# A hybrid decoder layer on eight cores: bounded gathers, folded squares, first tiles by chunk, and residual adds on GpSimd

## The chip, the cores and the metric

One Trainium2 chip; the program runs on all 8 cores, each with its own 512-token tiles and no exchange between cores. The metric is device time in microseconds of the slowest core, as the median of the runs.

## What is computed

One layer on x of 2 x 8192 x 1024 (float32), with products in bf16:

```
x = x + 0.5 * rms_norm(swiglu(rms_norm(x, ffn1_pre_g), ffn1_w_gu, ffn1_w_down), ffn1_post_g)
y = hybrid_mixer(rms_norm(x, mix_pre_g), w_in, conv_w, ..., w_o)
x = x + rms_norm(y, mix_post_g)
x = x + 0.5 * rms_norm(swiglu(rms_norm(x, ffn2_pre_g), ffn2_w_gu, ffn2_w_down), ffn2_post_g)

rms_norm(x, g) = x * rsqrt(mean(x * x) + 1e-6) * g
swiglu(x)      = (silu(gate) * up) @ w_down,   gate, up = split(x @ w_gu),   inner width 2816
```

The mixer has an RG-LRU recurrence over the sequence (512 channels, a convolution of width 4, two block-diagonal gates, a scan) and sliding-window attention (8 heads, window 128); their outputs are normed, joined and multiplied by w_o.

## The kernel before

**Tiles and steps.** Tokens are handled 512 at a time, channels on the partitions: X is 8 chunks of 128x512 float32. Each core runs 18 steps: in steps 0 to 15 its X goes through a first FFN (or, by a table, a second one on some cores in steps 13 to 15), in 16 and 17 through the second. Five tiles per core (mixers 0 to 4, steps 12 to 16) get attention and output projection and are handed on to steps 13 to 17. The recurrence is run for every step up to 15, one pass behind the FFN. Steps 0 and 1 share one pass, so that each weight tile serves two; every other step is a pass of its own.

**A pass.** TensorE does 22 gate-and-up tiles (`gu`, lines 624 to 642; 8 matmuls gate, 8 up, in two pairs of PSUM banks) and 8 down products (`down`, lines 655 to 671, 22 matmuls each). ScalarE does a tanh on the gate, VectorE two products; a bank is free for tile j+2 when these have read it (`gate_before`, `up_before`). Between them stand the side pieces: squares for a norm (`sq`, ScalarE), their adds on VectorE (`sa`, `ya`, `oa`), the matmuls with ones that sum them over the channels (`fin`, `sum_y`, `sum_o`; lines 676 to 682, 644 to 653, 770 to 775), and the scaled chunks (`nr`, `yr`, `or`). A norm f of step t feeds gate tiles, mx the recurrence, ln and la the two halves of the mixer, o its output, y the FFN's output. Each norm of 8 chunks adds its squares in two adds of two chunks into four chunks, summed by four matmuls; the y sums add pairs of chunks and use four (five from step 14 on), the o sums of mixers 0 to 2 four. `alone` lists the norms that skip the adds: f 0 and f 1.

**The order.** It is written out by hand in PLACES: for each pass and kind of piece a list of positions, where position n is that of the n-th of the 30 large tiles (0 to 21 gate and up, 22 to 29 down). Passes 3 to 10 share one list. All engines walk the same sorted list and skip what is not theirs, each waiting on semaphores. Where no position separates two pieces, an engine's queue is strictly in this order.

**Weights.** A ring of 5 slots. SyncE (`load`, line 1407) fetches tiles already stored as bf16; GpSimd casts those of pass 0 from float32 (`cast_load`, line 1259), gathers those of passes 13 to 15 by a table (`picked_load`, line 1268), and casts the second FFN's and the mixer's weights into DRAM beforehand (`chunk`, line 1289; `cast_plan`, line 346): in passes 2 to 11, six per pass, behind gate tiles 0, 4, 8 and 21 and down tiles 3 and 7. In passes 2 to 9 `xcopy` (line 1376) copies one eighth of three input tiles into z_save per pass. `zg` (line 1358) later gathers, for each mixer, the 128 rows of its residual from z_save, in which both the copied input and the stored results stand.

**The start.** SyncE issues X of steps 0 and 1 in four halves (lines 1465, 1497); GpSimd waits for the first half before the first weight tile and for the second before the next four (lines 1380 to 1385).

**The exposed chains.** From pass 15 on there is little independent work: behind the last `op` of mixer 3 (and 4) come the norm o, eight scalings and eight adds into the residual (`or`, line 1211), the squares, the norm f of step 16 (17) and its first gate tile, each waiting for the one before. At the end `yr` (line 1063) scales and adds the last step's eight chunks, and four stores follow.

Of the kernel before, what the change touches and what calls it, by code (L numbers as in the profile page):

```python
# [6 lines left out]
F32 = mybir.dt.float32  # L7
# [34 lines left out]
        "sq f": [-1.064, -1.009, -0.579, -0.377, .053, .548, .557, .787], "fin f": [.913], "nr f": [.189, .264,  # L42
        .293, .417], "sq f 2": [37.691, 38.076, 39.479, 40.174, 42.098, 44.425, 45.416, 45.631], "fin f 2":
        [50.143], "nr f 2": [45.586, 47.438, 49.002, 58.563], "xload": [-5.259, 7.42, 8.069, 8.42, 22.375, 39.878,
        44.456, 46.704], "yn": [60.056, 60.274], "sa f 2": [39.868, 43.723], "ya 0": [45.426, 48.029, 48.172,
        58.573], "ya 1": [45.239, 47.525, 56.023, 60.411]},
    2: {
        "yr 0": [-0.924, -0.558, -0.361, .117, .148, 2.194, 2.393, 4.573], "sq mx 0": [1.579, 3.15, 3.951, 4.634,
# [123 lines left out]
        [28.121, 28.465], "ya": [24.128, 27.144, 27.442]},  # L172
    17: {
        "yr": [1.8, 2.152, 8.44, 10.77, 16.05, 16.11, 18.59, 20.41], "zst": [11.172, 22.077, 24.082, 29.504],
        "yend": [-0.22], "yn": [.01], "ya": [23.5, 24.325, 27.334]},
}


# [1451 lines left out]
```

## Time and profile before

| | us |
|---|---|
| median of 3 runs | 2599.03 (2596.27 to 2600.65) |
| the profiled execution | 2601.06 |
| its span on the slowest core (core 6) | 2599.5 |
| spans of the others | 2586.2 to 2595.4 |
| mean granted TensorE clock of the cores | 0.986 to 0.989 |

All rows are of core 6 in the one profiled execution, in which times count from the span's start. A row of a timeline has start, length, engine, source line, operation, what it writes and reads, how many instructions are merged, and in brackets the idle time ahead of it with what ended it. PE is TensorE, PEld its weight load, DVE VectorE, ACT ScalarE, POOL GpSimd, SP SyncE; a q behind it is its queue of DMA issues.

### The profile page before, as it was taken

The numbers are of one execution on the slowest core, as the hardware profiler recorded it, in microseconds if no ns is written. First come the engines' busy times: TensorE is split into PE (matmuls) and PEld (weight loads), VectorE is DVE, ScalarE is ACT, GpSimd is POOL, SyncE is SP. The second block draws the span as 40 slices with busy tenths as digits, with TensorE's granted clock in tenths as the row PEclk, the third lists the DMA queues.
The fourth block names the chain that finished last, engine by engine and source line by source line (L and its number), as shares of the span: only waits on it lengthen the run. The fifth ranks groups of instructions, "written<-read, shape, count | busy, mean of one in ns | idle before, by whom it ended". The sixth has DMA issues, their size and how long they took to land.

```text
span 2599.5 us, 41414 instructions; the slowest of 8 cores (2586.2 to 2599.5 us)
## 1 busy us (share of the span) xinstructions
PE 2493.7 (96%) x11884; PEld 1128.5 (43%) x11884; DVE 1606.2 (62%) x2626; ACT 1445.8 (56%) x2423; POOL 216.9 (8%) x262
## 2 busy tenths in 40 slices
PE   6999999999999999999999999999999999799797
PEld 2444444444444444444444444444444444344243
DVE  4431877565656565656564776777875767577352
ACT  3122595646463737373736586785774758567421
POOL 1110000000000000000001000001222323000000
PEclk9999999999999999999999999999999999899898
DMA  9976677676868676767867676555557665365444
GB/s 204 172 160 146 154 181 187 179 192 174 207 171 214 174 213 174 218 183 229 206 209 200 202 198 193 184 182 183 192 164 240 208 200 185 120 211 158 134 157 135
DMA packets 177243, 480.47 MB, mean 185 GB/s; under 512 B 27712, under 2 KB 36032, under 8 KB 173568
## 3 DMA queue, kind: packets, MB, share of 16 engines
q1 hardware_dynamic: 135072, 356.67, 43.7%
q0 software_dynamic: 41952, 121.16, 22.5%
q8 instruction: 104, 1.70, 0.3%
q14 instruction: 115, 0.94, 0.1%
HBM read 454.72 MB, written 93.06 MB: 211 GB/s over the span
## 4 chain that ended last, share of the span: by engine, by line
PE 86%; DMA 4%; DVE 4%; ACT 3%; issue 3%; DVEq 0%; ACTq 0%; SPq 0%; POOLq 0%
PE ps L634 25%; PE ps L640 24%; PE ps L664 23%; PE ps L620 9%; DMA s_ring<-bd 2%; PE ps L681 1%; DMA s_ring<-bgu 1%; PE ps L696 1%; PE ps L744 1%; DVE s_hnf L1110 1%; PE ps L652 1%; PE ps L754 1%; DVE s_hnm L1110 0%; DVE s_y L1069 0%; DMA s_X<-xs 0%
## 5 line engine op out<-in xcount | busy, mean ns | idle before, releaser
L634 PE MATMUL ps<-s_hnf,s_ring 128*128 128x512 bf16 x3168 | 758.9, 381 | 26.9 <-DVE s_hnf L1110 15.6
L640 PE MATMUL ps<-s_hnf,s_ring 128*128 128x512 bf16 x3168 | 752.4, 381 | 0.0
L664 PE MATMUL ps<-s_act,s_ring 128*128 128x512 bf16 x2992 | 660.3, 379 | 11.2 <-DMA s_ring<-bd 9.6
L803 ACT ACTIVATE s_sg<-ps 128x512 f32<-128x512 f32 x396 | 235.3, 594 | 480.1 <-PE ps L634 477.2
L634 PEld LDWEIGHTS ps<-s_hnf,s_ring 128*128 128x128 bf16 x3168 | 306.9, 98 | 408.5 <-issue 53.3
L1036 DVE SCALAR_TENSOR_TENSOR s_sg<-s_sg,ps 128x512 f32<-128x512 f32 x396 | 270.9, 684 | 331.2 <-ACT s_sg L803 329.6
L640 PEld LDWEIGHTS ps<-s_hnf,s_ring 128*128 128x128 bf16 x3168 | 311.1, 98 | 377.3 <-issue 7.0
L664 PEld LDWEIGHTS ps<-s_act,s_ring 128*128 128x128 bf16 x2992 | 291.0, 98 | 365.2 <-issue 18.8
L1042 DVE TENSOR_TENSOR s_act<-ps,s_sg 128x512 bf16<-128x512 f32 x374 | 258.6, 692 | 74.8 <-PE ps L640 50.2
L620 PE MATMUL ps<-s_hnm,s_ring 128*128 128x512 bf16 x832 | 194.0, 382 | 5.3 <-DVE s_hnm L1110 5.0
L863 ACT ACTIVATE s_sqn<-s_X 128x512 bf16<-128x512 f32 x252 | 151.4, 624 | 65.0 <-DVE s_X L1073 42.9
L812 ACT ACTIVATE s_y<-ps 128x512 f32<-128x512 f32 x136 | 80.1, 589 | 162.5 <-PE ps L664 162.4
L1110 DVE SCALAR_TENSOR_TENSOR s_hnf<-s_X,s_vec,s_rs_n 128x512 bf16<-128x512 f32 x136 | 93.4, 745 | 92.0 <-ACT s_rs_n L879 91.7
L620 PEld LDWEIGHTS ps<-s_hnm,s_ring 128*128 128x128 bf16 x832 | 80.8, 98 | 105.3 <-issue 11.9
L1069 DVE SCALAR_TENSOR_TENSOR s_y<-s_y,s_gh,s_rs_y 128x512 f32<-128x512 f32 x136 | 99.8, 744 | 35.9 <-ACT s_rs_y L840 35.9
L885 ACT ACTIVATE s_xl<-ps 128x512 f32<-128x512 f32 x64 | 37.9, 595 | 132.1 <-DVE s_xl L1117 90.3
L803 ACT ACT_TABLE_LOAD x68 | 87.2, 1283 | 31.5 <-PE ps L634 30.6
L1054 DVE TENSOR_TENSOR s_sqn<-s_sqn 128x1024 bf16<-128x1024 bf16 x78 | 53.6, 687 | 82.0 <-ACT s_sqn L863 49.9
L1125 DVE SCALAR_TENSOR_TENSOR s_xc<-s_xl,s_vec,s_xc 128x512 f32<-128x512 f32 x128 | 96.0, 750 | 10.6 <-DVE s_xc L1125 0.5
L1110 DVE SCALAR_TENSOR_TENSOR s_hnm<-s_X,s_vec,s_rs_n 128x512 bf16<-128x512 f32 x120 | 83.4, 744 | 28.0 <-ACT s_rs_n L879 27.1
L1047 DVE TENSOR_TENSOR s_sqy<-s_sqy 128x512 bf16<-128x512 bf16 x68 | 28.5, 422 | 116.5 <-ACT s_sqy L824 116.3
L1278 POOL DMA_INDIRECT s_ring<-bgu,s_table x66 | 66.7, 1011 | 259.8 <-PE ps L640 155.3
(169 smaller groups left out, 2292.4 us busy)
## 6 DMA issues: line engine op xcount, KB each, us to landing
s_ring<-bgu SPq DMA_DIRECT2D x286, 512.0 KB, 4.7
s_ring<-bd SPq DMA_DIRECT2D x208, 352.0 KB, 3.5
s_ring<-bwin SPq DMA_DIRECT2D x114, 256.0 KB, 3.6
s_X<-xs SPq DMA_DIRECT2D x80, 256.0 KB, 3.9
z_save<-s_X SPq DMA_DIRECT2D x32, 512.0 KB, 5.1
s_ring<-wgu POOLq DMA_DIRECT2D x22, 512.0 KB
bgu<-s_ring SPq DMA_DIRECT2D x22, 512.0 KB, 8.2
bgu<-wgu POOLq DMA_DIRECT2D x22, 512.0 KB, 9.6
```

The source lines that it names most:

```text
L620: ins = pe.matmul(bank[:, 0:rhs.shape[2]], lhsT=slot(key)[:, kk * 128:(kk + 1) * 128], rhs=rhs[:, kk, :], start=(kk == 0), stop=(kk == 7))
L634: ins = pe.matmul(bg[:], lhsT=w[:, kk * 256:kk * 256 + 128], rhs=hnf[s % 2][:, kk, :], start=(kk == 0), stop=(kk == 7))
L640: ins = pe.matmul(bu[:], lhsT=w[:, kk * 256 + 128:kk * 256 + 256], rhs=hnf[s % 2][:, kk, :], start=(kk == 0), stop=(kk == 7))
L664: ins = pe.matmul(bank[:], lhsT=w[:, kk % HJ * 128:(kk % HJ + 1) * 128], rhs=act_of(s, kk), start=(kk == 0), stop=(kk == NJ - 1))
L803: ac.activation(out=sg[n % 2][:], in_=ps[2 * (n % 2)][:], func=AF.Tanh, scale=0.5).then_inc(*S["sig"](s, j))
L812: ac.activation(out=y_of(s, m), in_=bank[:], func=AF.Copy)
L863: ac.activation(out=square_of(kind, t, m), in_=src, func=AF.Square).then_inc(*S["osq"](kind, t, m))
L1036: ve.scalar_tensor_tensor(out=sg[n][:], in0=sg[n][:], scalar=1.0, in1=ps[2 * n][:], op0=ALU.add, op1=ALU.mult).then_inc(*S["gmul"](s, j))
L1042: ve.tensor_tensor(out=act_of(s, j), in0=ps[2 * n + 1][:], in1=sg[n][:], op=ALU.mult).then_inc(*S["act"](s, j))
L1069: ve.scalar_tensor_tensor(out=yt, in0=yt, scalar=gh[:, g + n:g + n + 1], in1=(rs_o if s == 1 else rs_y)[:], op0=ALU.mult, op1=ALU.mult).th ...
L1110: ve.scalar_tensor_tensor(out=dst, in0=src, scalar=vec[:, col + kk:col + kk + 1], in1=rs_of(kind)[:], op0=ALU.mult, op1=ALU.mult).then_inc ...
L1125: ve.scalar_tensor_tensor(out=x_c[:], in0=xl[:, c, kk:kk + NT], scalar=cw(c, kk), in1=x_c[:], op0=ALU.mult, op1=ALU.add).then_inc(*S["cv"] ...
```

## The change

It does the following.

- Copies into z_save are dropped; z_save holds only stored results. For mixers 0 to 2 `zg` gathers first from the input, waits for this, and then gathers from z_save; rows outside the bounds of each are skipped, so that one of the two moves the data.
- `sa`, `ya` (steps 2 to 13) and `oa` fold squares into the same two chunks, so that a finish is two matmuls. Norms f 16, f 17, o 3 and o 4 skip the adds and take eight matmuls.
- The first gate-and-up tile of steps 0 and 1, and the first two of steps 16 and 17, run chunk by chunk over gate and up.
- GpSimd does the adds of chunks 1, 3 and 5 into the residual for mixers 3 and 4 and for step 17.
- Casts have positions of their own: seven in pass 2, five each in passes 3 to 12 (four in the last), and the wait for the second FFN's weights is split into gate-and-up and down.
- At the start GpSimd casts two weight tiles at once, and three more when all of X of step 1 is in; SyncE issues X of step 1 when the first half of step 0 is in. The identity comes later, and TensorE waits for it only at its first transpose. The X halves are split at 1024 elements.
- All of PLACES is new. In it the squares and the finish of step 1's f norm stand ahead of the first gate tile.

```
PLACES (some of it)
 0:  "sq f" -1.064 ... .787   -> -18.625 ... -2.592;  "fin f" .913 -> -2.59
 3:  "sq f" 17.228 ... 24.855 -> 15.926 ... 23.553;  "sa f" 21.615, 24.888 -> 20.313, 22.291, 22.406
 3:  "cv" 16.157, 16.167, 18.406, 19.167, 22.629, 22.67, ... -> 17.252, 17.262, 19.302, 19.501, 22.583, 22.764, ...
 3:  "cast" -0.407, 2.172, 6.1, 9.1, 26.848
 13: "zg" 14.196 -> 14.84;  "or" 18.5 ... -> 18.874 ...      14: "zg" 15.595 -> 14.182;  "or" 17.845 ... -> 17.182 ...
 16: "yr" -0.982, -0.733, -0.708, -0.676, ... -> -1.318, -1.008, -0.776, -0.586, ...;  "fin mx" 1.386 -> 1.547
 17: "yn" .01 -> .738
```

```diff
-    return (kind, t) in (("f", 0), ("f", 1))
+    return (kind, t) in (("f", 0), ("f", 1), ("f", 16), ("f", 17), ("o", 3), ("o", 4))
+def y_folded(s):
+    return 2 <= s < 14
...
+        def on_pool(kind, t, m):
+            return m in (1, 3, 5) and ((kind == "or" and t >= 3) or (kind == "yr" and t == 17))
...
+            def gu_by_chunk(s, tiles):
+                for j in tiles:
+                    pe.wait_ge(*loaded(("gu", s, j)))
+                    if gate_before(s, j):
+                        pe.wait_ge(*gate_before(s, j))
+                    if up_before(s, j):
+                        pe.wait_ge(*up_before(s, j))
+                for kk in range(8):
+                    pe.wait_ge(*S["hn"]["f", s, kk])
+                    for j in tiles:
+                        w, pair = slot(("gu", s, j)), gu_turn[s, j] % 2
+                        gate = pe.matmul(ps[2 * pair][:], lhsT=w[:, kk * 256:kk * 256 + 128], ...)
+                        up = pe.matmul(ps[2 * pair + 1][:], lhsT=w[:, kk * 256 + 128:kk * 256 + 256], ...)
...
             def sa(kind, t, h):
-                ve.wait_ge(*S["osq"][kind, t, 4 * h + 3])
+                ve.wait_ge(*S["osq"][kind, t, 2 * h + 3])
                 if h:
-                    ve.wait_ge(*S["sqa"][kind, t, 0])
-                ve.tensor_tensor(out=sqn[:, 4 * h:4 * h + 2, :], in0=sqn[:, 4 * h:4 * h + 2, :],
-                                 in1=sqn[:, 2:4, :], op=ALU.add).then_inc(*S["sqa"](kind, t, h))
+                    ve.wait_ge(*S["sqa"][kind, t, h - 1])
+                more = 4 if h == 1 else 2
+                ve.tensor_tensor(out=sqn[:, 0:2, :], in0=sqn[:, 0:2, :], in1=sqn[:, more:more + 2, :],
+                                 op=ALU.add).then_inc(*S["sqa"](kind, t, h))
...
-                if i == 0:
-                    po.wait_ge(*S["xcp"][2, 7])
-                po.indirect_dma_start(out=X[(13 + i) % 2]..., in_=z_save[...], in_offset=...)
+                if i < 3:
+                    po.indirect_dma_start(out=xt, ..., in_=xs_rows, ..., bounds_check=16 * 128 - 1, oob_is_err=False)
+                    po.wait_ge(*S["g_x"][i])
+                po.indirect_dma_start(out=xt, ..., in_=z_save[0:rows, :], ..., bounds_check=rows - 1, oob_is_err=False)
...
+            def or_(i, m):
+                if on_pool("or", i, m):
+                    xt = X[(13 + i) % 2][:, m, :]
+                    po.wait_ge(*S["g_z"][i])
+                    po.wait_ge(*S["dn2"][i, m])
+                    po.tensor_tensor(out=xt, in0=xt, in1=mixed(i)[:, m, :], op=ALU.add).then_inc(*S["obp"](i, m))
...
+            cast_load(0)
+            cast_load(1)
+            po.wait_ge(*S["xld14"][1,])
+            for u in range(2, NSLOT):
+                cast_load(u)
             po.dma_start(out=ident[:], in_=ident_d[:, :]).then_inc(*S["c_idn"]("ident"))
-            po.wait_ge(*S["xld00"][0,])
-            cast_load(0)
-            po.wait_ge(*S["xld04"][0,])
-            for u in range(1, NSLOT):
-                cast_load(u)
...
             for t in range(2):
+                if t:
+                    sp.wait_ge(*S["xld00"][0,])
                 for m in (0, 4):
                     xload_half(t, m)
...
-        table[:, i] = ((src - SAVE0 + 3) if own >= 0 else i) * 128 + p
+        table[:, i] = (src - SAVE0) * 128 + p if own >= 0 else 1 << 20
+        if i < 3:
+            table[:, 2 * NMIX + 2 + i] = (13 + i) * 128 + p if own < 0 else 1 << 20
```

## Rows read from the trace of the kernel before

**Rows 1.** The page's busy time, share of the span and instructions of each engine.

```profile
PE 2493.7 (96%) x11884; PEld 1128.5 (43%) x11884; DVE 1606.2 (62%) x2626; ACT 1445.8 (56%) x2423; POOL 216.9 (8%) x262
```

**Rows 2.** The chain that ended last, in order of time: start us, us, what.

```profile
486.69 18.99 PE ps L664 x88
```

**Rows 3.** Groups of instructions by line: busy us, mean ns of one, idle before them.

```profile
L681 PE MATMUL ps<-s_sqn,s_ones 128*128 128x512 bf16 x168 | 48.0, 398 | 33.9 <-DVE s_sqn L1054 22.2 <-ACT s_sqn L863 11.6
...
L1054 DVE TENSOR_TENSOR s_sqn<-s_sqn 128x1024 bf16<-128x1024 bf16 x78 | 53.6, 687 | 82.0 <-ACT s_sqn L863 49.9 <-ACT s_sqn L1000 31.7 <-issue 0.3
...
L1163 DVE TENSOR_TENSOR_SCAN s_hseq<-s_a_t,s_hsin,s_i_t 128x512 f32<-128x512 f32 x64 | 82.2, 1284 | 8.9 <-DVE s_i_t L1157 5.5
```

**Rows 4.** TensorE's waits, whole span: us in total, times, longest.

```profile
PE ps L681 <- DVE s_sqn L1054: 22.2, 7, 9.6
...
PE ps L634 <- DMA s_ring<-bgu: 6.9, 3, 3.0
```

**Rows 5.** TensorE's waits from 250 to 1400 us.

```profile
PE ps L664 <- DMA s_ring<-bd: 6.4, 6, 2.3
```

**Rows 6.** The timeline of pass 5, ahead of and in its down products.

```profile
733.95 0.56 POOL L1292 DMA_DIRECT2D bgu<-wgu  x1 [49.90 <-PE ps L634]
...
746.56 3.61 PE L664 MATMUL ps<-s_act,s_ring 128*128 128x512 bf16 x16 [2.25 <-DMA s_ring<-bd]
```

**Rows 7.** DMA issues: engine, count, median us from issue to landing.

```profile
s_X<-z_save,s_table POOLq DMA_INDIRECT x5, 10.5
```

**Rows 8.** The timeline of the start.

```profile
9.16 0.74 POOL L1265 DMA_DIRECT2D s_ring<-wgu  x1 [6.86 <-DMA s_X<-xs]
...
17.25 5.39 DVE L1110 SCALAR_TENSOR_TENSOR s_hnf<-s_X,s_vec,s_rs_n 128x512 bf16<-128x512 f32 x8 [10.78 <-ACT s_rs_n L879]
22.60 4.61 SPq L1404 DMA_DIRECT2D bgu<-s_ring  x2
...
22.77 3.57 PE L634 MATMUL ps<-s_hnf,s_ring 128*128 128x512 bf16 x8 [7.13 <-DVE s_hnf L1110]
...
42.50 1.89 PE L634 MATMUL ps<-s_hnf,s_ring 128*128 128x512 bf16 x8
```

**Rows 9.** The tile s_X from 0 to 50 us, its DMAs' time to landing.

```profile
DMA to landing us min/median/max: 7.1/12.5/18.8
```

**Rows 10.** Stretches of 1 us: length, busy us of each engine, granted clock, DMA share, GB/s.

```profile
2284.00:2285.00 1.00, 1.00 (x5) 0.43 (x4) 1.00 (x2) 0.00 (x0) 0.00 (x0) 0.67 0.00 0
...
2287.00:2288.00 1.00, 1.00 (x5) 0.34 (x4) 0.55 (x1) 0.04 (x1) 0.00 (x0) 0.62 0.64 123
...
2468.00:2469.00 1.00, 1.00 (x5) 0.36 (x4) 0.00 (x0) 0.99 (x2) 0.00 (x0) 0.67 0.00 0
```

**Rows 11.** The timeline of the second chain.

```profile
2445.55 1.41 DVE L1219 SCALAR_TENSOR_TENSOR s_ycat<-s_ycat,s_vec,s_rs_o 128x512 f32<-128x512 f32 x2 [2.54 <-ACT s_rs_o L879]
2446.89 0.68 DVE L1223 TENSOR_TENSOR s_X<-s_X,s_ycat 128x512 f32<-128x512 f32 x1
...
2461.11 5.39 DVE L1110 SCALAR_TENSOR_TENSOR s_hnf<-s_X,s_vec,s_rs_n 128x512 bf16<-128x512 f32 x8 [3.17 <-ACT s_rs_n L879]
...
2462.01 5.22 PE L634 MATMUL ps<-s_hnf,s_ring 128*128 128x512 bf16 x8 [2.90 <-DVE s_hnf L1110]
...
2467.36 1.28 ACT L803 ACT_TABLE_LOAD   x1 [6.70 <-PE ps L634]
...
2469.37 0.69 DVE L1036 SCALAR_TENSOR_TENSOR s_sg<-s_sg,ps 128x512 f32<-128x512 f32 x1 [2.87 <-ACT s_sg L803]
...
2473.02 1.89 PE L634 MATMUL ps<-s_hnf,s_ring 128*128 128x512 bf16 x8
```

**Rows 12.** The timeline of the first chain.

```profile
2259.64 5.38 DVE L1110 SCALAR_TENSOR_TENSOR s_hnf<-s_X,s_vec,s_rs_n 128x512 bf16<-128x512 f32 x8
...
2274.00 1.89 PE L634 MATMUL ps<-s_hnf,s_ring 128*128 128x512 bf16 x8
```

**Rows 13.** The timeline of the end.

```profile
2594.30 1.28 DVE L1073 TENSOR_TENSOR s_X<-s_X,s_y 128x512 f32<-128x512 f32 x2
```

More of the change, by code:

```diff
@@ L41 @@
     0: {
[L42 to L46, printed above, removed]
@@ L179, in att_pass @@
+CAST_FIRST = {2: 0} | {s: 7 + 5 * (s - 3) for s in range(3, 13)} | {13: 56}
+CASTS = {s: cast_chunks()[CAST_FIRST[s]:CAST_FIRST[s + 1]] for s in range(2, 13)}
+CASTS[0] = [("w_lru", "win", n, 0, 1024) for n in range(4)]
 def att_pass(i):
@@ L212, in norm_pieces @@
     if not alone(kind, t):
-        out["sa " + kind] = [("sa", kind, t, h) for h in range(n // 4)]
+        out["sa " + kind] = [("sa", kind, t, h) for h in range(3 if n == 8 else 1)]
     return out
@@ L243, in finish_pieces @@
     if i < 3:
-        out["oa"] = [("oa", i, m) for m in (0, 2, 4, 6)]
-    else:
-        out["sa o"] = [("sa", "o", i, h) for h in range(2)]
+        out["oa"] = [("oa", i, m) for m in (2, 4, 6)]
     return out
@@ L262, in pass_pieces @@
         out["xload"] = [("xload", s + 1, m) for m in range(8)]
-    if 2 <= s < 10:
-        out["xcopy"] = [("xcopy", n, s - 2) for n in range(3)]
+    if s in CASTS:
+        out["cast"] = [("cast", s, n) for n in range(len(CASTS[s]))]
     for i in range(NMIX):
@@ L421, in emit @@
     down_at = {n: p for p, n in down_turn.items()}
-    casts = cast_plan()
-    cast_total = {}
-    for chunks in casts.values():
-        for group, *_ in chunks:
-            cast_total[group] = cast_total.get(group, 0) + 1
+    cast_last = {chunk[0]: chunk[1:] for s in sorted(CASTS) for chunk in CASTS[s]}
+    pace, tile = {}, None
+    for p in order:
+        if p[0] in ("gu", "down"):
+            tile = p
+        elif p[0] == "cast":
+            pace[p[1:]] = tile
     with contextlib.ExitStack() as stack:
@@ L673, in yend @@
             def yend(s):
-                sum_y(s, y_terms(s)[-1][0])
+                for term, after in y_terms(s):
+                    if after == 8:
+                        sum_y(s, term)
             def fin(kind, t):
@@ L1274, in picked_load @@
                 po.wait_ge(*S["back%d" % (kept % NSLOT)][weights[kept][0]])
-                last = [c for where in sorted(casts) for c in casts[where] if c[0] == "w_2"][-1]
-                po.wait_ge(*S["w_2"][last[1:]])
+                group = "w_2g" if name[:3] == "wgu" else "w_2d"
+                po.wait_ge(*S[group][cast_last[group]])
                 both = bgu[index] if name[:3] == "wgu" else bd[index][col // (HJ * 128)]
@@ L1287, in position, with cast @@
                     picked_load(u)
-            def chunk(s, n):
-                for group, name, index, col, cols in casts.get((s, n), ()):
-                    po.wait_ge(*(S["gate"][s, n] if n < NJ else S["dhalf"][s, n - NJ]))
-                    po.dma_start(out=bf16_copy(name, index, col, cols), in_=given[name][index][:, col:col + cols],
-                                 max_dma_last_dim=4096).then_inc(*S[group](name, index, col, cols))
+            def cast(s, n):
+                group, name, index, col, cols = CASTS[s][n]
+                kind, t, at = pace[s, n]
+                po.wait_ge(*S["gate" if kind == "gu" else "dhalf"][t, at])
+                po.dma_start(out=bf16_copy(name, index, col, cols), in_=given[name][index][:, col:col + cols],
+                             max_dma_last_dim=4096).then_inc(*S[group](name, index, col, cols))
             def gu(s, j):
@@ L1297, in gu @@
                     position(stored(("gu", s, j)))
-                chunk(s, j)
             def down(s, m):
@@ new lines, in zg, with yr @@
+                rows = (sources(i)[-1] - SAVE0 + 1) * 128
+                po.indirect_dma_start(out=xt, out_offset=None, in_=z_save[0:rows, :],
+                                      in_offset=bass.IndirectOffsetOnAxis(ap=table[:, i:i + 1], axis=0),
+                                      bounds_check=rows - 1, oob_is_err=False).then_inc(*S["g_z"](i))
+            def yr(s, m):
+                if on_pool("yr", s, m):
+                    po.wait_ge(*S["ya"][s, m])
+                    po.tensor_tensor(out=x_of(s)[:, m, :], in0=x_of(s)[:, m, :], in1=y_of(s, m),
+                                     op=ALU.add).then_inc(*S["ybp"](s, m))
```

201 lines of the change are left out of this document (116 added, 85 removed), and 197 rows, old and new, of the table PLACES.

## The prediction

> **What bounds the kernel now.** I read the page's busy times first: TensorE is busy for 2493.7 us, 96% of the span [rows 1]. At the full rate (2.4 GHz) 88 matmuls of 128x512 take 18.99 us in the chain that ended last, 0.216 us each [rows 2]. So in the body of the kernel a matmul taken out is worth 0.216 us, as long as ScalarE, VectorE and the DMAs keep up. The list of groups gives the matmuls that only add up squares: 168 on line 681, and four more on s_hnp by the code, 172 in all; the adds on VectorE ahead of them take 0.687 us (1024 wide) [rows 3]. The waits of TensorE come next: 22.2 us for added squares [rows 4], and between 250 us and 1400 us, nine passes, only six waits (6.4 us) for down weights as the largest sum [rows 5]. The timelines then show where these are: the start, the two exposed chains (passes 15 to 16 and 16 to 17) and the end.
>
> **Folded squares.** By the code a finish of 8 chunks goes from 4 matmuls to 2 for the 14 f norms of steps 2 to 15 (28 fewer) and the 16 mx norms (32); the y sums of passes 2 to 13 go from 4 to 2 (24), the o sums of mixers 0 to 2 from 4 to 2 (6). Together 90; two of them (mx 15) stand in the first chain's stretch, so 88 x 0.216 = 19.0 us. The finishes f 16, f 17, o 3 and o 4 go from 4 to 8, but their squares come slower than the matmuls, so they are priced with the chains. Against it VectorE gets one more 0.687 us add in each of 30 norms (20.6 us), and y folds that are 1024 wide; it is covered by TensorE's work, since VectorE is busy 62% of the span [rows 1] and TensorE hardly stops there [rows 5]. If that cover is gone, the price is that of the rival "late fold" below. Term: -19.0 us.
>
> **Copies and casts.** The 24 copies of input tiles into z_save go, and the casts of passes 3 to 10 leave the place right before the down products (position 21; the new ones are at -0.4 to 9.1 and 26.8). A cast issued at 733.95, with a copy behind it, stands just ahead of a 2.25 us wait for s_ring<-bd at 746.56 [rows 6]; the six waits [rows 5] are of this kind. With neither there any more I take the 6.4 us as gone; what is late next would be the up product, which has its weights. The waits for gate and up weights (6.9 us [rows 4]) stay. Term: -6.4, between +3 and -10.
>
> **Bounded gathers.** For mixers 0 to 2 one gather becomes two, the second behind the first's landing on GpSimd's queue. Behind that wait stand GpSimd's loads of picked weights in passes 13 and 14. The gather of before lands in 10.5 us (median) [rows 7]. The bounds are skipped rows, so of the two only one moves the 2 MB: the wait is 10.5 us on the cores whose rows come from the input (cores 2, 3, 6, 7), and short on the others. A picked load is asked for four weight tiles ahead, at least 4 x 3.45 = 13.8 us (16 matmuls a tile), so it hides; the residual that needs the rows comes some four positions later. A bounds check has no row; its ends are 0 and 10.5 us for each of three. I take 0. For everything new that can wait in the placed order I add +2 us, from the size of one such wait.
>
> **The start.** X is issued from 1.5 us on, its four halves land 7.1 to 18.8 us after their issue (median 12.5) [rows 9]. The first weights are issued at 9.16, when a quarter of X is there, and they are in at 22.60, where their store back is issued; at 22.77 the gate product starts, at 0.43 us a matmul, though VectorE had begun its chunks at 17.25 (the weights were last). The loop of full tiles begins at 42.50 [rows 8]. In the changed order two weight tiles start at once, and the finish of step 1, which needs all of step 1's X, stands ahead of the first gate product. Up to that product six transfers of 1 MB must be in (4 of X, 2 of weights read as f32). Before, about 5.3 of them (4 of X, the first weights, a part of the second) were in at 22.5. The first X half took 7.1 us from 1.5; I count 3.5 of these as its transfer, so the work began near 5 and one took 3.4. So all six are in at 25.0; squares, finish and its last matmul give 27.9; 16 matmuls at first slow, 6.0; two further tiles at 3.45. That is 40.8 against 42.5. Term: -1.7; between -4.4 (X lands 18.8 us after its last issue, at some 22.4, as before) and +3 (both queues hold each other up). The Trainium skill says that each DMA engine takes turns between the queues that have work for it (DMA: Bandwidth & Descriptors, on arbitration); by that alone X would be late by the weights' two tiles, which is what the count of six has already.
>
> **Second chain (pass 16 to 17).** Before, from the first scaled chunk (2445.55) to the first normed one (2461.11) are 15.6 us [rows 11]. Three adds leave VectorE's row; two in a row last 1.28 us and one 0.68, so each is 0.60 [rows 11, 13]: -1.8. The two folding adds go: the one in the middle -0.6, the last -0.85 with its wait; and behind the last square stands one matmul and not two at the slow rate: -0.6. The finish of o 4 saves 0.35. Together -4.2. GpSimd must be through with chunk 5 by the time ScalarE wants it: it gets it 5.2 us after the start and ScalarE is at it at 7.1, so an add may take 1.9 us. No row has a GpSimd add; the nearest are VectorE's own add, 0.68 us [rows 11], below, and the chain's slowest instruction of this width, the scan at 1.28 us [rows 3], doubled to 2.6, above. I take 1.3, nearer the lower end, as the scan is also one pass over two inputs: hidden. At 2.6 the chain ends 1.6 us later. The skill gives 4497 ns for such an add of 2048 columns (GPSIMD Engine Reference, 3.1), by an estimate 1.1 us for 512.
>
> Then tiles 0 and 1 **by chunk**. Before, the gate product goes at the pace of the norms (8 chunks, 5.2 us from 2462.01), the up product follows at half rate, the granted clock is 0.67 inside 2468 to 2469, that is half before and full after [rows 10], and tile 2 starts at 2473.02, 11.0 us after the first matmul [rows 11]. Now 4 matmuls a chunk cost 4 x 0.427 = 1.7 us at 1.2 GHz, more than the 0.67 us between norms. The clock came back 6.7 us after the first matmul here, with breaks between them; from 2284 to 2288, without a break, it was low for some 3.3 us [rows 10]. I take 5: 12 matmuls slow and 20 fast, 9.4 us. But now both gate results end at the very end, and tile 2 may start only when ScalarE has loaded its table (1.28 us, begun when the gate is done) and done the tanh, and VectorE its product: 2.70 us from 2467.36 to the end of the one begun at 2469.37 [rows 11], some 2.3 us behind the last matmul. A second table switch (the norm of y 16, placed between the two tanh) holds tile 3 by a further 0.9 us. Before, 11.0 + 3.5 to tile 3; now 9.4 + 2.3 + 3.5 + 0.9 = 16.1 against 14.5. This part of the edit loses 1.6 us. Term of the chain: -4.2 + 1.6 = -2.6, between -6 and +2.
>
> **First chain (pass 15 to 16).** The same removals plus one residual piece less ahead of the norms: these began at 2259.64 [rows 12], now some 4.7 us sooner. But tile 2 stands behind the finish of mx 15, whose last chunk waits for VectorE behind norms, residuals and the first gate product; counted through in the new order it comes at 2271.0 against 2274.00 [rows 12]. Term: -3.0, between -6 and +1.
>
> **End.** Eight scalings and eight adds on VectorE, the last two at 2594.30 [rows 13], lose three adds: 3 x 0.60 = -1.8 us, between 0 and -2.4.
>
> **Sum.** -19.0 - 6.4 + 2 - 1.7 - 2.6 - 3.0 - 1.8 = -32.5 us. The profiled execution took 2601.06 us (span 2599.5 and 1.6 around it), 2.0 above the median of the runs shown; against it the sum is 2568.6, against the median 2599.03 it is 2566.5. I say 2567.
>
> **Rivals.**
> "Transfers stay": the 6.4 us come back in other places, since casts last to pass 12 now, and the double gather costs one wait of half its 10.5 us. Time 2567 + 6.4 + 5 = 2578. For it: before, the last casts were over early in pass 11, and nine now fall in passes 11 and 12, where the waits for gate and up weights stand (6.9 us [rows 4]). Against: less is moved. Chance 0.2.
> "Shared port": GpSimd's add and VectorE's two-input instructions hold each other up, each of nine adds costing VectorE its own length. The three places then gain nothing from the move: 9 x 0.6 = 5.4 us, time 2572. No row speaks to it. The skill says that GpSimd shares its memory interface with VectorE, with contention where VectorE reads two inputs (GPSIMD Engine Reference, 8), which all of these do. Chance 0.15.
> "Late fold", the slower one: the third add of f in passes 3 to 10 stands at 22.4, its last square at 23.55, behind a ScalarE copy that waits for a down product (22 matmuls, 4.75 us). VectorE stands still meanwhile, and behind it wait the convolution and the gate product of the recurrence. Cover is one down tile; if less than that is left in each of 13 passes, TensorE loses up to 4.75 us in each, 62 us: 2629. It decides from 2.5 us a pass. Chance 0.03.
> "Squares not on the path": had fewer matmuls only moved waits, the body would gain nothing: 2567 + 19 = 2586. Against it TensorE stands still for almost nothing there. Chance 0.04.
>
> **Numbers.** The forecast has 0.58. The range that holds 8 in 10 takes it with its bounds, the port and most of the transfers: 2555 to 2580. Faster by over 0.2% (5.2 us, about what a measurement here can tell from none) 0.96; same 0.01; slower 0.03.
>
> **What would show it.** Lines of squares: 128 matmuls on the norms instead of 172, and 30 fewer on the sums of y and o. The waits for s_ring<-bd before down products gone in passes 5 to 10. Norms of step 17 beginning 11.4 us behind the scaling, and tile 2 waiting 2.3 us for VectorE's product behind 32 matmuls. The first gate product at 28 and full tiles from 41. A GpSimd add under 1.9 us, VectorE's adds beside it still 0.68. Wrong would be: a body pass as long as before, new waits for weights over 8 us, or VectorE waits named by TensorE in passes 3 to 10.

## The result, and the profile of the changed kernel

The changed kernel takes 2583.3 us (median of 5 runs), the kernel before 2599.4 (2596.27 to 2602.92): ratio 0.9936, 95% interval 0.9922 to 0.995. It is faster by 16 us, half of the 32.5 that the sum gave, and lies outside the range of 2555 to 2580. One of the five took 3052.6 us, with the clock of one die at 0.81; such slow runs occur with most kernels here, and ratios, ranges and the medians of the experiments leave them out (the other four: 2580.2 to 2583.9).

The profiled execution took 2580.2 us. Its slowest core is core 3, no longer core 6. By core the spans are:

```profile
core 0: 2568.3 us, clock 0.989
...
core 3: 2578.7 us, clock 0.986
...
core 6: 2573.3 us, clock 0.986
core 7: 2578.4 us, clock 0.986
```

Core 6 had 2599.5 us before and is 26.2 shorter here, core 3 had 2592.9 and is 14.2 shorter, core 7 is 12.6 shorter. Much of this difference is chance. In 69 other executions of the kernel before, the mean span of every core lies between 2590.4 and 2592.0 us, while one and the same core differs by 16 us or more between executions: core 6 was the last one in the trace that the forecast read, but it is no slower core than the others. In the four executions of the changed kernel the means are 2579.9 us for core 3, 2577.0 for core 7 and 2568.2 to 2575.7 for the other six, so these two do end later now. The mean over all cores fell by 18 us. The rows below are of core 3.

The page's busy line, and the two groups that answer to [rows 1, 3]:

```profile
PE 2477.3 (96%) x11810; PEld 1121.4 (43%) x11810; DVE 1625.9 (63%) x2624; ACT 1456.7 (56%) x2430; POOL 221.9 (9%) x250
...
L1100 DVE TENSOR_TENSOR s_sqn<-s_sqn 128x1024 bf16<-128x1024 bf16 x100 | 68.5, 685 | 69.2 <-ACT s_sqn L901 68.8
```

```profile
L719 PE MATMUL ps<-s_sqn,s_ones 128*128 128x512 bf16 x116 | 39.6, 416 | 40.8 <-ACT s_sqn L901 33.7 <-DVE s_sqn L1100 6.5 <-issue 0.2
```

TensorE has 74 matmuls less in all; the adds of squares are 100 of 0.685 us instead of 78. TensorE's waits at the finishes grew from 33.9 to 40.8 us; most of them are now for ScalarE's squares and not for VectorE's adds, and the longest, 12.6 us, is at the start.

To compare stages I take the first tanh of a pass as its mark. Between two marks of the body the time is shorter by 1.1 us where nothing else happens (core 0, passes 4 and 5: 529.7 and 655.0 before, 527.9 and 652.1 after), where six matmuls of 0.216 us are 1.3.

TensorE's waits on core 3 (us in total, times, longest), which answer to [rows 4, 5]:

```profile
PE ps L719 <- ACT s_sqn L901: 33.7, 13, 12.6
PE ps L629 <- DMA s_hnf<-hn_save,s_table: 7.6, 1, 7.6
...
PE ps L719 <- DVE s_sqn L1100: 6.5, 2, 5.9
PE ps L670 <- DMA s_ring<-bgu,s_table: 5.9, 1, 5.9
```

No wait for down weights (s_ring<-bd) is left between 250 and 1400 us on any core; before, each core had 2.0 to 6.4 us of it. The waits for gate weights between 1400 and 2200 us (3.0 to 6.9 us by core) are gone too; on core 3, 3.8 us of such waits are new in passes 2 and 9. In their place stand two new ones: 7.6 us for the gathered normed input, ahead of pass 11 (6.0 to 8.1 us on the eight cores), and 5.9 us for a picked gate weight (one fetched by the table) in pass 13. GpSimd's timeline of core 3 there shows why (start, length, what, and in brackets the idle time ahead with what ended it):

```profile
1815.33 0.94 POOL L1332 DMA_INDIRECT s_ring<-bgu,s_table  x1 [7.51 <-PE ps L676]
1817.19 1.01 POOL L1428 DMA_INDIRECT s_X<-xs,s_table  x1 [0.92 <-issue]
1829.65 0.99 POOL L1433 DMA_INDIRECT s_X<-z_save,s_table  x1 [11.45 <-DMA s_X<-xs,s_table]
1830.91 0.96 POOL L1332 DMA_INDIRECT s_ring<-bgu,s_table  x1 [0.27 <-issue]
```

GpSimd stands 11.45 us between the two gathers, and the next weight is asked for at 1830.91 only. In passes 13 and 14 only cores 3 and 7 take their rows from the input (cores 2 and 6 do so only in pass 12); on the six others the first gather skips its rows, and the gap in pass 13 is 2.1 to 3.2 us, as on core 0:

```profile
1818.30 1.00 POOL L1433 DMA_INDIRECT s_X<-z_save,s_table  x1 [2.13 <-DMA s_X<-xs,s_table]
```

There the wait for the picked weight in pass 13 is 0 to 3.0 us, on core 7 it is 5.0.

The second chain, to be laid beside [rows 11]:

```profile
2422.11 1.41 DVE L1271 SCALAR_TENSOR_TENSOR s_ycat<-s_ycat,s_vec,s_rs_o 128x512 f32<-128x512 f32 x2 [24.40 <-ACT s_rs_o L917]
2423.44 0.68 DVE L1277 TENSOR_TENSOR s_X<-s_X,s_ycat 128x512 f32<-128x512 f32 x1
2423.68 1.57 POOL L1448 TENSOR_TENSOR s_X<-s_X,s_ycat 128x512 f32<-128x512 f32 x1 [45.27 <-DVE s_ycat L1271]
2424.04 2.41 DVE L1271 SCALAR_TENSOR_TENSOR s_ycat<-s_ycat,s_vec,s_rs_o 128x512 f32<-128x512 f32 x2
...
2436.99 5.39 DVE L1162 SCALAR_TENSOR_TENSOR s_hnf<-s_X,s_vec,s_rs_n 128x512 bf16<-128x512 f32 x8 [3.46 <-ACT s_rs_n L917]
2437.89 0.59 PE L645 MATMUL ps<-s_hnf,s_ring 128*128 128x512 bf16 x1 [2.91 <-DVE s_hnf L1162]
...
2446.98 1.28 ACT L841 ACT_TABLE_LOAD   x1 [10.43 <-PE ps L645]
...
2449.81 3.55 PE L670 MATMUL ps<-s_hnf,s_ring 128*128 128x512 bf16 x8 [2.32 <-DVE s_sg L1075]
```

From the first scaling to the first norm are 14.9 us, where the sum had 11.4 and before were 15.6. A pair of scalings that stands beside GpSimd's add lasts 2.41 us, one without it 1.41, and all of the difference is in its first, which lasts 1.75 us and not 0.75:

```profile
2424.04 1.75 DVE L1271 SCALAR_TENSOR_TENSOR s_ycat<-s_ycat,s_vec,s_rs_o 128x512 f32<-128x512 f32 x1
```

This comes three times here, three times in the first chain and three times at the end, where 2563.85 to 2575.27 are 11.4 us and before the same stretch took 10.2. The second half is as forecast on this core: 32 matmuls in 9.6 us (9.4 forecast), the low clock for the first 5.1 us of them (2.8 to 5.5 us by core), tile 2 waiting 2.32 us for VectorE's product. But tile 2 then runs at the low rate again (3.55 us for 8). So it does on cores 5, 6 and 7 (3.34 to 3.45 us); on cores 0, 1, 2 and 4 it has the full rate, as on core 1 behind the same wait:

```profile
2443.68 1.89 PE L670 MATMUL ps<-s_hnf,s_ring 128*128 128x512 bf16 x8 [2.32 <-DVE s_sg L1075]
```

### The profile page after: what moved, and what is told of

Its sections match the earlier page's. It is cut to its first block, busy times and chain, and to the rows that moved or that the text cites. A ratio compares the mean times of both kernels' runs of the same rounds, so it can differ in the third digit from the quotient of the medians.

```text
span 2578.7 us, 41214 instructions; the slowest of 8 cores (2563.6 to 2578.7 us)
## 1 busy us (share of the span) xinstructions
PE 2477.3 (96%) x11810; PEld 1121.4 (43%) x11810; DVE 1625.9 (63%) x2624; ACT 1456.7 (56%) x2430; POOL 221.9 (9%) x250
## 4 chain that ended last, share of the span: by engine, by line
PE 88%; DMA 4%; DVE 4%; issue 2%; ACT 1%; DVEq 0%; SPq 0%; POOL 0%; ACTq 0%; POOLq 0%
PE ps L700 25%; PE ps L670 24%; PE ps L676 24%; PE ps L629 9%; PE ps L734 1%; DMA s_X<-xs 1%; PE ps L719 1%; DMA s_X<-xs,s_table 1%; DMA s_ring<-bgu 1%; PE ps L782 1%; DVE s_y L1119 1%; PE ps L794 1%; DVE s_ycat L1271 0%; DMA s_ring<-bwin 0%; DVE s_sg L1075 0%
## 5 line engine op out<-in xcount | busy, mean ns | idle before, releaser
L670 PE MATMUL ps<-s_hnf,s_ring 128*128 128x512 bf16 x3120 | 742.4, 381 | 17.0 <-DVE s_sg L1075 7.3
L676 PE MATMUL ps<-s_hnf,s_ring 128*128 128x512 bf16 x3120 | 737.9, 379 | 0.0
L670 PEld LDWEIGHTS ps<-s_hnf,s_ring 128*128 128x128 bf16 x3120 | 302.4, 98 | 386.3 <-issue 35.1
L676 PEld LDWEIGHTS ps<-s_hnf,s_ring 128*128 128x128 bf16 x3120 | 305.8, 98 | 369.4 <-issue 2.6
L1100 DVE TENSOR_TENSOR s_sqn<-s_sqn 128x1024 bf16<-128x1024 bf16 x100 | 68.5, 685 | 69.2 <-ACT s_sqn L901 68.8
L629 PE MATMUL ps<-s_hnf,s_ring 128*128 128x512 bf16 x360 | 85.5, 385 | 8.0 <-DMA s_hnf<-hn_save,s_table 7.6
```

What stands on the lines that cost most here:

```text
L629: ins = pe.matmul(bank[:, 0:rhs.shape[2]], lhsT=slot(key)[:, kk * 128:(kk + 1) * 128], rhs=rhs[:, kk, :], start=(kk == 0), stop=(kk == 7))
L670: ins = pe.matmul(bg[:], lhsT=w[:, kk * 256:kk * 256 + 128], rhs=hnf[s % 2][:, kk, :], start=(kk == 0), stop=(kk == 7))
L676: ins = pe.matmul(bu[:], lhsT=w[:, kk * 256 + 128:kk * 256 + 256], rhs=hnf[s % 2][:, kk, :], start=(kk == 0), stop=(kk == 7))
```

## The experiments

Each was timed in turn with the kernel before, and every edit is against the changed kernel. Times are medians. A difference to the changed kernel that is said to be by the ratios is the difference of the two ratios times 2600 us. Between marks I compare single executions, core by core.

**The adds back on VectorE.**

```
 def on_pool(kind, t, m):
-    return m in (1, 3, 5) and ((kind == "or" and t >= 3) or (kind == "yr" and t == 17))
+    return False
```

> The changed kernel (2583.3 us) with all nine adds of chunks 1, 3 and 5 back on VectorE. My theory now (shared port): a two-input instruction of VectorE that runs beside a GpSimd add takes 1.0 us longer, against 0.6 us that the moved add saves. Then the version without it is 3 x 0.4 = 1.2 us faster in each of the two chains and at the end, 2 to 4 us in all: 2580. Rival (the move helps, what was lost in the chains is by chunk): 9 x 0.6 = 5.4 us slower, 2589. In the trace: VectorE's pair of scalings and adds at 1.41 us again and not 2.41; from the first scaling to the first norm of step 17 some 14 us where it is 14.9.

Measured: 2574.84 and 2582.35 us; too few runs for a ratio, so the verdict is from the trace. Second chain of core 3:

```profile
2415.97 1.41 DVE L1271 SCALAR_TENSOR_TENSOR s_ycat<-s_ycat,s_vec,s_rs_o 128x512 f32<-128x512 f32 x2 [24.40 <-ACT s_rs_o L917]
...
2417.91 0.75 DVE L1271 SCALAR_TENSOR_TENSOR s_ycat<-s_ycat,s_vec,s_rs_o 128x512 f32<-128x512 f32 x1
2418.57 0.69 DVE L1277 TENSOR_TENSOR s_X<-s_X,s_ycat 128x512 f32<-128x512 f32 x1
2419.17 0.75 DVE L1271 SCALAR_TENSOR_TENSOR s_ycat<-s_ycat,s_vec,s_rs_o 128x512 f32<-128x512 f32 x1
...
2429.64 5.39 DVE L1162 SCALAR_TENSOR_TENSOR s_hnf<-s_X,s_vec,s_rs_n 128x512 bf16<-128x512 f32 x8 [3.46 <-ACT s_rs_n L917]
...
2441.53 1.89 PE L670 MATMUL ps<-s_hnf,s_ring 128*128 128x512 bf16 x8 [2.32 <-DVE s_sg L1075]
```

Two chunks take 2.53 us here and 2.94 with GpSimd; first scaling to first norm is 13.7 us instead of 14.9, and the end takes 10.2 instead of 11.4, 1.2 us less on all eight cores. So each of the nine adds costs 0.4 us net: it saves VectorE 0.6 and holds it up by 1.0. Tile 2 is at the full rate here although it waited the same 2.32 us. So it is on all six cores that have this wait in this run, against three of six (1, 2 and 4) in the changed kernel; on cores 0 and 6, where TensorE stops within the 32 matmuls instead, it takes 3.25 and 3.32 us.

**The first query product later.**

```
-    "q": [-5.071, .22, 1.081, 1.222]      # pass 11
+    "q": [-1.394, .22, 1.081, 1.222]
```

> The changed kernel with the first product of queries of mixer 0 back from position -5.071 to -1.394 of pass 11, so 3.7 positions (about 13 us) later; everything else stays. Theory: TensorE's wait of 6 to 8 us for the gathered normed input between passes 10 and 11, found on every core, comes from that place alone, since the store and the gather end when they end; it goes, and the time is 6 us less: 2577. Rival (the gather itself is late, as GpSimd's queue or the DMA engines are held up by the casts): the wait only moves to the next user of the rows, and the time is within 2 us of 2583.

Measured: 2577.73 us (2576.46 to 2580.31), ratio 0.992 [0.9907, 0.9933]. The wait for the gathered input is gone on all eight cores. Core 3 now waits 3.4 us for down weights near that place (1.6 to 4.7 us by core); between the marks of passes 10 and 11 the cores gain 3.6 to 5.7 us of their 6 to 8. The theory holds, with part of the gain taken by the next late transfer.

**The two gathers apart.**

```
-    "zg": [14.84]                       # pass 13 (pass 14: 14.182)
+    "zg": [14.84], "zgz": [17.84]       # (14.182 and 16.9)
...
-    po.wait_ge(*S["g_x"][i])            # behind the first gather
+    # wait and second gather are now the piece zgz
```

> The changed kernel with the second gather of the residual of mixers 1 and 2 placed 3 positions (about 10 us) behind the first on GpSimd's queue, so that the loads of picked weights between them no longer wait for the first one's landing. Theory: the wait of 5.9 us for s_ring<-bgu in pass 13 goes on cores 3 and 7 (3 us on the others); these two set the end with 2578.7 and 2578.4 us of span, the next has 2574.3, so the time falls by 4 us: 2579. Rival (the weights are late because the casts and gathers fill the DMA engines): the wait stays at 4 us or more and the time within 1 us of 2583.

Measured: 2583.72 us, ratio 0.9952 [0.9931, 0.9973], so not faster. The wait for the picked weight is down to 0.4 us on core 3 and 0 on core 7, and pass 13 is 7.8 and 7.5 us shorter there. Over the executions (nine against four) the mean span of core 3 falls by 9.9 us and that of core 7 by 7.5. But the other six cores now have their rows late, and their means rise by 3.5 to 11.2 us. VectorE of core 0, in passes 13 and 14:

```profile
DVE s_y L1273 <- DMA s_X<-z_save,s_table: 4.7, 1, 4.7
```

```profile
DVE s_y L1273 <- DMA s_X<-z_save,s_table: 9.4, 1, 9.4
```

and core 0 is the slowest of the profiled execution with 2588.3 us. The mechanism is as stated and the fix was wrong: the same order of pieces is early for one core and late for another, since each core waits for another one of the two gathers.

**By chunk with one tile, and with none, in steps 16 and 17.**

```
-if s >= 16 and j < 2:
-    if j == 0:
-        gu_by_chunk(s, (0, 1))
+if s >= 16 and j == 0:
+    gu_by_chunk(s, (0,))                 # whole_tiles: no such branch at all
     return
```

> The changed kernel with only tile 0 by chunk in steps 16 and 17, tile 1 whole behind it (the start is left as it is). Theory: by chunk with two tiles, both gate results end last and tile 2 waits 2.3 us for VectorE's product; with one tile the gate of tile 1 ends 3.5 us before its up product, less of this is exposed, and 16 matmuls beside the norms are fewer than TensorE can do at the low clock, so it stops in between. I expect 1 to 2 us less for each chain: 2580. Rival (the two tiles by chunk pay as they fill the time between the norms): 1 to 3 us slower, 2586.

> The changed kernel with no tile by chunk in steps 16 and 17: the gate product of tile 0 follows the normed chunks, its up product and tile 1 stand whole behind it, as before the change. Theory: by chunk with two tiles costs 2.5 us in the second chain and 0 to 2 in the first (the run with one tile by chunk); the forecast had worked out 1.6 for the two tiles against none, so whole tiles should give 1 to 3 us: 2581. If it is as fast as one tile by chunk (2578.2), doing tile 0's up product between the norms is worth nothing; rival (by chunk pays in itself, only two tiles are too many): 2583 or more, above one tile by chunk by 4 us.

Measured: one tile 2578.22 us, ratio 0.992 [0.9907, 0.9933]; whole tiles 2584.49, ratio 0.9937 [0.9899, 0.9976]. From the last tanh of pass 16 to the fifth of pass 17 the eight cores take 98.7 to 100.7 us with two tiles by chunk, 95.8 to 96.9 with one and 98.4 to 98.9 with none (99.1 to 100.7 in the kernel before). So two tiles by chunk lose 1.0 us to none in the mean (1.6 forecast), and one tile by chunk is worth 2.6 us over none; the forecast had not looked at this third case. The 1.0 us is not the forecast's reason, however: it is 1.5 to 2.1 us on the four cores whose tile 2 is slow, and -0.2 to 0.5 on the four where it is not. In the first chain the three cases overlap (110.0 to 113.2 us).

**The start.** Three kernels: the input loads of before; with them the weights' order of before as well; and in that, one square later.

```
-for t in range(2):                       # SP, input: a wait ahead of step 1's halves
-    if t:
-        sp.wait_ge(*S["xld00"][0,])      # and loads with max_dma_last_dim=1024
+for t in range(2):                       # input_as_before
...
-cast_load(0); cast_load(1); po.wait_ge(*S["xld14"][1,]); rest from 2
+po.wait_ge(*S["xld00"][0,]); cast_load(0); po.wait_ge(*S["xld04"][0,]); rest from 1   # start_as_before
...
-"sq f 2": [-0.526, 8.665, ...
+"sq f 2": [7.9, 8.665, ...               # start_mended, with both edits above
```

> The changed kernel with the first input loads as they were: no limit of 1024 elements on a DMA's last dimension, and step 1's halves issued at once instead of behind the landing of step 0's first half. The first two weight tiles still start at once. Theory: the forecast's term for the start failed because the input's halves of step 1 are issued only after a wait (the four issues take 13.8 us on core 3 instead of 2.6), so with this the last one is in at 25 us and not at 27, and the first gate product stands at 28 instead of 29.9: 1.5 to 2.5 us less, 2581. Rival (the DMA engines are simply full until 27 us): the first half of step 0 comes later than 11.8 us, the last one at 27 again, and the time is within 1 us of 2583.

> The changed kernel with both orders of the start as they were (input loads as in the run beside this one, and the first weight tile behind the first half of step 0, the second behind its second half); the finish of step 1 still stands ahead of the first gate product, and tile 0 is still by chunk. Theory (six transfers of 1 MB have to be in, in whatever order): the full rate begins within 1 us of the changed kernel's, 2583. Rival (weights at once hold the input up): the input is in 2 to 4 us sooner, and the time is 2580.

> The changed kernel with input loads and first weight tiles in the order of before (the run start_as_before, 2594), and the first square of step 2's input moved from -0.526 to 7.9 in pass 0, behind the first tanh. Theory: in start_as_before the first gate product began at 24.0 us (29.9 in the changed kernel), but ScalarE then stood 15.2 us at that one square, whose input was issued late, and the first tanh came at 42.9 us (36.6). With the square later the first tanh stands at 30 to 31 us, the third and fourth gate products (tiles of step 1) wait for nothing, and the time is 5 us below the changed kernel: 2578. Rival (the weights of the next tiles are not in before 40 us, whatever ScalarE does): the time is 2583 or more.

Measured: 2594.26 us (ratio 0.9976 [0.9966, 0.9985]), 2594.36 (0.9988 [0.9976, 1.0]) and 2580.64 (2578.22 to 2582.22; 0.9913 [0.9879, 0.9946]). In the first two the input came in sooner (first gate product at 26.80 and 24.00, where it was 29.93), and yet they were 11 us slower: all four times forecast for them failed. The changed kernel's start, core 3, then input_as_before, start_as_before and start_mended:

```profile
27.22 1.15 ACT L901 ACTIVATE s_sqn<-s_X 128x512 bf16<-128x512 f32 x2 [1.73 <-DMA s_X<-xs]
...
29.93 0.63 PE L645 MATMUL ps<-s_hnf,s_ring 128*128 128x512 bf16 x1
...
42.53 1.89 PE L670 MATMUL ps<-s_hnf,s_ring 128*128 128x512 bf16 x8
```

```profile
40.04 0.63 ACT L901 ACTIVATE s_sqn<-s_ycat 128x512 bf16<-128x512 f32 x1 [11.48 <-DMA s_ycat<-xs]
```

```profile
24.00 0.63 PE L645 MATMUL ps<-s_hnf,s_ring 128*128 128x512 bf16 x1
...
40.98 0.63 ACT L901 ACTIVATE s_sqn<-s_ycat 128x512 bf16<-128x512 f32 x1 [15.20 <-DMA s_ycat<-xs]
...
45.36 0.58 PE L645 MATMUL ps<-s_hnf,s_ring 128*128 128x512 bf16 x1 [13.19 <-DVE s_act L1081]
```

```profile
30.77 0.60 ACT L841 ACTIVATE s_sg<-ps 128x512 f32<-128x512 f32 x1
...
36.66 1.89 PE L670 MATMUL ps<-s_hnf,s_ring 128*128 128x512 bf16 x8
```

With input and weights in the old order the first gate product is 5.9 us earlier, at 24.00. But ScalarE's list has a square of step 2's input (in s_ycat) ahead of the first tanh. That input is asked for behind the stores of the weights and lands 12 us later, and everything behind stands: ScalarE 15.2 us, TensorE 13.2 (ScalarE 11.5 us in input_as_before). With the square moved the kernel is 14 us faster than start_as_before, and the full tiles begin at 36.66 and not at 42.53. At the mark of pass 2 all cores are 4.2 to 7.4 us ahead of the changed kernel; the whole time is 2.5 us less by the medians and 6 by the ratios, whose intervals overlap, so how much of it arrives at the end is not shown.

**The folded sums done twice.**

```
+if width(kind) == 8 and not alone(kind, t):
+    pe.wait_ge(*terms[-1][1])
+    for n, (squares, ready) in enumerate(terms):
+        pe.matmul(bank[:], lhsT=ones[:], rhs=squares, ...)
 for n, (squares, ready) in enumerate(terms):
```

> The changed kernel with the two matmuls of each folded norm of eight chunks done twice, the first time into the same bank with no use: 2 more matmuls in each of 30 norms, 60 in all, as many as the folding took out there. Theory (TensorE bounds the body, 0.216 us each): 60 x 0.216 = 13.0 us slower, 2596; since TensorE waits anyway at the finish of mx 15 and in pass 0, 12 to 13. Rival (squares were not on the path of the body): 0 to 4 us, 2583 to 2587.

Measured: 2597.56 us, ratio 0.9992 [0.9982, 1.0002], 14.6 us above the changed kernel by the ratios (13 forecast). In passes 4 to 8 it adds 0.86 us a pass (core 3 against the changed kernel: 1.3 us at pass 4, 4.7 at pass 8), which is four matmuls of 0.216.

**Casts and copies.**

```
-    "cast": [-0.407, 2.172, 6.1, 9.1, 26.848]      # passes 3 to 10
+    "cast": [.01, 4.01, 8.01, 21.01, 25.01]        # casts_at_down, copies_and_casts
...
+po.dma_start(out=spare[...], in_=xs[13 + n][:, cols])   # copies_again, copies_and_casts: 3 a pass, 3 to 9
```

> The changed kernel with the five casts of passes 3 to 10 at 0, 4, 8, 21 and 25, so one of them right before the first down product (21) again, as in the kernel before, where six casts stood at 0, 4, 8, 21, 25 and 29 and up to three copies beside them. The changed kernel has no wait for s_ring<-bd between 250 and 1400 us on any core; the kernel before had 2.0 to 6.4 us of it. Theory (the cast at 21 holds the first down weights up): 1 to 5 us of these waits come back, and the time is 2 to 3 us longer: 2586. Rival (it was the copies of input tiles, which are gone here too): no such wait over 0.5 us, and 2583.

> The changed kernel with the copies of input tiles of before added again in passes 3 to 9 (three of 256 KB each at 15.046, 19.218 and 24.604, 21 in all, into a scratch tensor that nothing reads), the casts left where the change puts them. If the copies were what held the down weights up, 2 to 6 us of waits for s_ring<-bd come back between 250 and 1400 us, and the time is 2 to 5 us longer than 2583. If neither alone does it: under 1 us of such waits, 2583.

> The same copies and the casts of casts_at_down together. If only both together hold the down weights up (a cast and a copy right ahead of the first down product, as in the stretch shown of pass 5), 2 to 6 us of waits for s_ring<-bd come back here and not in the run beside it. If these waits stay under 1 us in both, the cause is neither, but the places of the input loads (10.7 to 18.7 before, 10.7 to 22.1 after) or of the product that stands there, and stays open.

Measured: 2582.66 us, ratio 0.994 [0.9925, 0.9955]; 2588.39, 0.9959 [0.9945, 0.9973]; 2595.58, 0.9991 [0.9979, 1.0003]. TensorE's waits of core 0 from 250 to 1360 us, with the casts alone, the copies alone, and both:

```profile
PE ps L670 <- DMA s_ring<-bgu: 0.3, 1, 0.3
```

```profile
PE ps L673 <- DMA s_ring<-bgu: 3.2, 4, 1.8
```

```profile
PE ps L703 <- DMA s_ring<-bd: 4.8, 5, 2.3
PE ps L673 <- DMA s_ring<-bgu: 2.6, 2, 2.4
```

The casts moved back bring next to nothing (down weights 0 to 0.9 us by core). The copies alone bring 3.1 to 7.0 us of waits for gate weights by core (0 to 3.8 in the changed kernel) and 1.0 us for down weights on one core; both together also bring 2.3 to 4.8 us for down weights, on five cores of eight. By the ratios the copies cost 6 us and both cost 14. That is their price in the changed kernel's order and not what the change gained by dropping them: in the mean over the cores both cost 9.8 us of span, of which 6.4 fall into pass 9, where the kernel before, with its own copies and casts, is only 2.0 us slower than the changed one.

**What was found, put together.** Adds on VectorE, query later, one tile by chunk, and the second gather one load behind the first (15.9 in passes 13 and 14); then the same with the mended start.

> The changed kernel with four things undone or mended at once: all adds on VectorE, the first query product of mixer 0 at -1.394, only tile 0 by chunk in steps 16 and 17, and the second gather of mixers 1 and 2 one picked load behind the first (positions 15.9), not three. What the single ones gave on a core (from their marks: adds 1.5 us in each chain and at the end, queries 4.5, one tile 2.5 and 0 to 2) adds up to 12 to 14 us, and the wait of 5.6 us of cores 3 and 7 in pass 13 should be under 2 us, with VectorE's wait for the rows on cores 0 and 1 under 2 us as well (it was 4.7 and 9.4 with three loads between). I expect 2568, the forecast for the whole change. Rival (what goes in one place comes back as a wait in another): over 2573.

> The kernel all_mended (2568 as measured undisturbed) with the start of start_mended. If the start gains 5 us and nothing takes it back, 2563. Rival (an earlier start only brings forward the waits for transfers of pass 0 and 2): 2568.

Measured: 2568.0 us (2566.3 to 2572.1), ratio 0.9888 [0.9871, 0.9905]; and 2565.05 (2563.87 to 2571.9), ratio 0.9847 [0.9785, 0.991]. The second is 18 us below the changed kernel by the medians, and both are faster than either kernel; their own ranges overlap, so what the mended start adds is not told apart. The gathers are still a compromise: in the first of the two no core waits over 0.7 us for a picked weight, and VectorE still stands 3.7 to 4.8 us for its rows on the six cores that take them from z_save.

## Why the prediction missed, step by step

**Faster, and for the largest term: right.** "Folded squares" (-19.0) has the right mechanism. In the body a pass gives 1.1 us where 1.3 was counted, and the doubled sums cost what 60 matmuls cost (14.6 us for 13.0). "Late fold" and "squares not on the path" fell with that, though the second, with 2586, comes nearest to the measured time: a hit by number alone.

**Copies and casts (-6.4): right for the waits named.** The waits for down weights did go: 6.4 us on core 6, 4.1 in the mean of the cores. The cast at position 21 alone does not make them; in the changed order it takes casts and copies together to bring a part back. The 3.0 to 6.9 us of waits for gate weights that the prediction let stand (most of them early in pass 11) went as well, and they did not come back with copies and casts in passes 3 to 10, so what ended them stays open.

**Bounded gathers (0) and everything new that can wait (+2): the step that failed first.** It was priced at 0 because a picked load is asked for 13.8 us ahead. The gap it has to hide was taken as 10.5 us; it was 11.45, and the load, asked for at 1830.91, then still has to be moved, a time that the step put at nothing. The wait of 5.9 us on core 3 and 5.0 on core 7 (5.6 with pass 14) followed, and these are the cores that end last. The prediction had cores 2 and 6 among them; in passes 13 and 14 they are not. The other new wait, 6.0 to 8.1 us ahead of pass 11 on every core, was in the diff: a query product moved from -1.394 to -5.071, some 13 us earlier, to a place 7.6 us ahead of its gather's landing on core 3. The change's table of places was not read for it. Together 13.5 us on core 3, and 9.5 in the mean of the cores, instead of 2. The rival "Transfers stay" had the first of these with 5 us, but its other half, waits for gate weights in passes 11 and 12, went the other way.

**The start (-1.7): 0 on core 3, right in the mean.** At the mark of pass 2 the cores have gained between -0.2 and 3.8 us, 1.8 in the mean. The input was fully in at 27.1 us on core 3 (24.8 to 27.4 by core) and not at 25.0: step 1's halves are issued behind step 0's landing, an edit that the count of six transfers left out; with this edit undone they are in at 24.0. The step asked only when TensorE could begin, and not what stands behind on ScalarE.

**The chains (-2.6 for the second, -3.0 for the first) and the end (-1.8): the other step that failed.** From the last tanh of one pass to that of the next the first chain gave 2.0 to 4.2 us by core, the second between a gain of 1.8 and a loss of 1.3, and the end costs 1.2 us by its rows. What failed is GpSimd's add, counted as hidden. Its length was taken as 1.3 us; it shows 1.57 to 1.58, still under the bound of 1.9, and yet it is not hidden. The rival "Shared port" was right in its mechanism and had 0.15: each add costs VectorE 1.0 us, more than the 0.6 it takes away. The nine adds were priced at -5.4 us and cost 3.6. The first chain's number is right although its three adds cost 1.2 us and did not gain 1.8; what made up for it was not followed, so this is partly luck. The Trainium skill (SBUF — State Buffer, "SBUF: two separate sides") says that such an instruction of VectorE and one of GpSimd hold the port pair in turn for their whole length, the first to start going first. The rows agree: GpSimd's add, which starts at 2423.68, ends 1.13 us behind the end of VectorE's add (2424.12), and the scaling that follows lasts 1.0 us longer. By an estimate from the Trainium skill's 4497 ns for 2048 columns (GPSIMD Engine Reference, 3.1) an add alone would take 1.12 us; no run here has one alone.

**The sum, by marks.** Core 3: 12.9 us gained up to pass 10, 7.0 given back by pass 11, 8.6 gained up to pass 13 (3.4 of it waits for gate weights that are gone), 5.9 given back by the wait in pass 13, 4.8 gained in the rest up to the end of pass 15, 2.7 in the first chain; 1.2 and 0.7 lost in the second and at the end: 14.2.

The mean of the eight cores: 1.8 up to pass 2, 10.9 up to pass 10, 5.0 lost by pass 11, 6.0 gained up to pass 13, 0.9 lost in it, 4.7 gained up to the end of pass 15, 2.8 and 0.4 in the chains, 0.7 lost at the end: 20 us in these two executions, 18 over all. The two failed steps, 7.5 us for the waits and 9.0 for the adds, come to 16.5 us, about what the forecast had too much; the misses of the other terms balance in the mean.

**Open.** Why the first 32 matmuls of step 17 stay at the low clock longer on some cores than on others, which goes with a slow tile 2 (last section), and whether GpSimd's adds have a part in it. Which core ends last changes from run to run (core 3 in the profiled run, core 1 with 2582.4 us in another), and what makes one core's span differ by 16 us or more between executions was not looked for.

## What to carry to other kernels

Before you price a change on the slowest core of one trace, look at the cores' spans in other executions: here that core was 26 us faster afterwards, the cores gained 18 in the mean, and the kernel 16. Price it then on every kind of core, since a gather that is short on six can be long on two, and these end last. Read each moved place in a hand-placed order as an edit of its own, against the landing of what it waits for, and ask on each in-order queue what stands behind the wait: one query, one gather and one square ahead of a tanh made waits of 7.6, 5.9 and 15.2 us on core 3. Work moved to GpSimd to relieve VectorE is not free when both read two inputs from the same memory: count its length on VectorE's side too.

## What the hardware showed that was not expected

A GpSimd add of 128x512 f32 takes 1.57 us beside VectorE's add and makes VectorE's next two-input instruction last 1.75 us where it lasts 0.75 without it. After the 32 matmuls of step 17 and a wait of 2.32 us, the next 8 took 1.89 us on some cores and 3.3 to 3.6 on others of the same execution. Over the profiled executions of the eleven kernels with two tiles by chunk this comes 66 times: 40 times 6 to 10 of the 32 had been at the low rate, and the next 8 had the full one; 26 times 11 to 14 had, and the next 8 were slow. An indirect gather whose rows are all skipped still holds its queue for 2.1 to 5.1 us until it counts as landed in the changed kernel, one that moves them 10.3 to 12.6.
